# Conditioning of two transformer blocks: steps of two weight chunks with one turning product, moved from the attention levels into dense layers

## The chip, the cores and the metric

The kernel runs on one NeuronCore of a Trainium2 chip. The metric is the device time of one execution in microseconds (us); three runs are given, and one further execution was profiled. TensorE is called PE below, VectorE DVE, ScalarE ACT, GpSimd POOL and the DMA-issuing SyncE SP.

## The reference

One input of 256 tokens by 1024 features passes two blocks of layers. The first block has a state-space branch (SSD, 32 heads in four groups, both directions), a pooling branch and a routed expert layer. The second block has two layers: feed-forward, attention, feed-forward. The attention of layer 0 is a chunked gated linear attention (GLA) beside a dense latent attention (MLA), that of layer 1 a neighbourhood attention.

What the change touches is the conditioning. Every layer scales, shifts and gates its activations with vectors that come from a small condition `c` (and `c_ctx` for the context tokens) by a very wide product:

```python
mod_l = jax.nn.silu(c) @ ada_w[l] + ada_b[l]        # (1, 1024) @ (1024, 9216), for l = 0, 1
mod_c = jax.nn.silu(c_ctx) @ ada_w[l] + ada_b[l]
# the first block: silu(c) @ w_ada + b_ada, (1, 1024) @ (1024, 6144), and the same for c_ctx
```

So 6144 + 2 x 9216 columns of 1024 rows are read from HBM (96 MB), and each is used for four row vectors only. Everything is float32. The results are needed one column per feature on the partitions: `mod1[128, 48, 2]` and `mod2[l][128, 72, 2]`.

## The kernel before

**Weights.** All weights pass a ring of three slots in SBUF (`RAW`, `NSLOT` = 3, 1 MB each). SP loads them in the order of a plan (`Sync.load`): load j waits until the user of load j-3 is done. A weight of a dense layer is *split* for accuracy: ACT copies it rounded into `HR`, DVE subtracts this from the raw one into `LR` (`Scalar.cut`, `Vector.cut`), and each dense product is three products (`prod`). Its raw slot is free when DVE's subtraction is done. A conditioning chunk is not split: PE reads it out of `RAW`, and the slot is free when PE has used it. `HR` and `LR` have three slots too, numbered by the same j.

Each engine runs its own program in a written order. ACT and DVE split weights only inside `take()`, which counts each weight of the plan, conditioning chunks too:

```python
def take(self):
    j = super().take()
    self.cut(j + 2)
    return j
```

So at the moment when ACT (or DVE) takes weight j it splits everything up to place j+2 of the plan, and waits for its landing if need be, before anything else of its program goes on. `tiles()` takes one weight, lets the caller work on its 128-feature tiles, and then makes a conditioning step where `bg` is true; `linear_pe` (L447) does the same on PE.

**A conditioning step** (`conditioning_pe`, `_act`, `_dve`) uses one chunk, 256 columns of 1024 rows. `K.CS[:, k, :]` holds the four condition vectors for rows 128k to 128k+127, padded to 32 columns. PE makes eight products with `CS[:, k, :]` stationary and the 256 columns moving, the one for k into the partitions 32(k%4) to 32(k%4)+31 of one bank: four column tiles of the array, side by side, each with a quarter of the sum over k. ACT copies this [128, 256] bank to `mrow`. In the next step PE turns it: `mrow` (two halves of 128 columns) is stationary, and `quarters` [128, 4], which adds the four quarters, moves. DVE scales, adds the bias and writes two tiles of `mod`. A float32 product shows in the trace as two weight loads and two matmuls.

**Jobs.** `first` has 8 chunks and runs ahead of everything. `later` (16) and `ada2[0]` (36) run one after the other from the input projection on: one step after each of its 13 weights (`xbc_pe`), then, in the SSD groups (`ssd_pe`, `ssd_act`, `ssd_dve`), one step at every second of the 21 places q of each of four groups. `ada2[1]` (36) runs in layer 0 of the second block: one step after the weight `glr`, one in each of six state updates, two in each of 14 *levels* of the GLA (`gla_pe`), the last in the first places of the latent attention. The first feed-forward network (`ffn_pe`, weights `f1i` layer 0) and the others have none. In a feed-forward network each pair of 128-feature tiles uses a gate weight and an up weight; ACT applies SiLU, DVE multiplies, ACT rounds the product and DVE takes the remainder.

A level of the GLA is 16 products of 64 x 128 by 64 x 128 float32 (`pairs`), for which DVE, ACT and POOL prepare the operands one level ahead in two buffers, and four predicated copies by DVE out of the banks.

Of the kernel before, what the change touches and what calls it, by code (L numbers as in the profile page):

```python
# [113 lines left out]
class Ring:  # L114


    def __init__(self, name, sems, raws):
        self.name, self.sems, self.raws, self.plan, self.first = name, sems, raws, [], {}
        self.depth = len(raws)
# [58 lines left out]
class Tensor(Engine):  # L178
# [39 lines left out]
    def weights(self, name, lead, row, kt, col, cols, split, runs=False):  # L218


        K, j = self.K, self.take()
        spec = (name, lead, row, kt, col, cols, split, runs)
        if len(self.ring.plan) == j:
            self.ring.plan.append(spec)
        assert self.ring.plan[j] == spec, (j, spec)

        def view(t):
            return t[:, 0:kt * cols].rearrange("p (k n) -> p k n", k=kt)

        if split:  # L230
            return j, Split(view(K.HR[:, j % NSLOT, :]), view(K.LR[:, j % NSLOT, :]))
        return j, view(self.ring.raw(j))
# [41 lines left out]
class Vector(Elementwise):  # L274
# [8 lines left out]
    def cut(self, upto):  # L283

        K, ring = self.K, self.ring
        while self.ncut <= min(upto, len(ring.plan) - 1):
            j = self.ncut
            name, lead, row, kt, col, cols, split, runs = ring.plan[j]
            if split:
                n = kt * cols  # L290
                self.wait_ge(*ring.landed(j))
                self.wait_ge(*K.act.of("hi", ring.name, j))
                if j >= NSLOT:
                    self.wait_ge(*K.pe.of("w", ring.name, j - NSLOT))
                self.tt(K.LR[:, j % NSLOT, 0:n], ring.raw(j)[:, 0:n], K.HR[:, j % NSLOT, 0:n].bitcast(F32),
                        SUB).then_inc(*K.dve("lo", ring.name, j))
            self.ncut += 1
# [10 lines left out]
class Scalar(Engine):  # L308
# [11 lines left out]
    def cut(self, upto):  # L320

        K, ring = self.K, self.ring
        while self.ncut <= min(upto, len(ring.plan) - 1):
            j = self.ncut
            name, lead, row, kt, col, cols, split, runs = ring.plan[j]
            if split:
                n = kt * cols
                self.wait_ge(*ring.landed(j))
                if j >= NSLOT:
                    self.wait_ge(*K.pe.of("w", ring.name, j - NSLOT))  # L330
                self.act(K.HR[:, j % NSLOT, 0:n], ring.raw(j)[:, 0:n],
# [153 lines left out]
def conditioning_pe(T, K, job, s):  # L485
# [3 lines left out]
    if s:  # L489
# [5 lines left out]
        for q in range(2):  # L495
            r = T.mm(b[:, 4 * q:4 * q + 4], K.mrow[c % 2][:, q * 128:q * 128 + 128], K.quarters[:, :], True, True)
        r.then_inc(*pe("turned", c))
    if s < job.n:
        c = job.base + s
        j, w = T.weights(job.name, job.lead, 0, 8, job.order[s] * 128, 256, False)  # L500
        T.wait_ge(*T.ring.landed(j))
# [7 lines left out]
        pe.note("w", T.ring.name, j)  # L509
# [14 lines left out]
def conditioning_dve(V, K, job, s):  # L524
    pe, dve = K.pe, K.dve
    if s:
        c, at = job.base + s - 1, job.order[s - 1]
        x = K.ps("turned", c)[:, 0:8].rearrange("p (q c) -> p q c", q=2)
        V.wait_ge(*pe.of("turned", c))
        V.stt(job.dst[:, at:at + 2, :], x[:, :, job.v0:job.v0 + 2], 0.5 if at // 8 in job.half else 1.0,  # L530
              job.bias[:, at:at + 2].unsqueeze(2).broadcast_to([128, 2, 2]), MUL, ADD).then_inc(*dve("mod", c))
        K.free(dve, "turned", c)
    if s < job.n:
        V.take()
# [135 lines left out]
class Kern:  # L670
    def __init__(self, nc, dram, out, ctx):
# [31 lines left out]
        self.quarters = sb("quarters", [128, 4], F32)  # L703
        self.mrow = [sb(f"mrow{i}", [128, 256], F32) for i in range(2)]
# [3 lines left out]
        self.later = Job("w_ada", None, range(16, 48, 2), 0, self.v("b_ada", 0, 48), self.mod1, (), 8)  # L708
        self.ada2 = [Job("ada_w", i, range(0, 72, 2), 2, self.v("ada_b", 72 * i, 72), self.mod2[i], half, 24 + 36 * i)
# [67 lines left out]
def setup_dve(V, K):  # L777

    dve, q = K.dve, K.quarters[:, :]
    V.fill(K.CS[:, :, :], 0.0).then_inc(*dve("cs zero"))  # L780
    V.wait_ge(K.loaded["first"], 32)
    V.tt(q, K.ident[:, 0:4], K.ident[:, 32:36], ADD).then_inc(*dve())
    for i in (64, 96):
        V.wait_ge(*dve.last)
        V.tt(q, q, K.ident[:, i:i + 4], ADD).then_inc(*dve("quarters"))
# [99 lines left out]
def xbc_act(S, K):  # L885
# [3 lines left out]
    for k in range(8):  # L889
        if k % 2 == 0:  # L890
            S.step(2 if k else 3)
        scaled_act(S, K, "h1", k, K.X[:, k, :], 512, o.sc, o.sh, o.tmp, [dve.of("mod", k // 2 * 2 + 1)])
# [50 lines left out]
def xbc_dve(V, K):  # L943
    o, pe, dve, act = K.one, K.pe, K.dve, K.act
    V.jobs = [K.first]
    for k in range(8):
        if k % 2 == 0:
            V.step(2 if k else 3)
# [58 lines left out]
def ssd_pe(T, K):  # L1007
# [28 lines left out]
    for g in range(4):  # L1036
# [23 lines left out]
        for q in range(16 + LAG):  # L1060
# [8 lines left out]
            if q % 2 == 1:  # L1069
# [7 lines left out]
def ssd_act(S, K):  # L1077
    o, pe, dve, act = K.one, K.pe, K.dve, K.act
    for g in range(4):
# [14 lines left out]
        for q in range(16 + LAG):  # L1094
# [9 lines left out]
            if q % 2 == 1:  # L1104
# [4 lines left out]
def ssd_dve(V, K):  # L1109
    o, pe, dve, act = K.one, K.pe, K.dve, K.act  # L1110
    V.wait_ge(K.loaded["tri"], 32)
    for g in range(4):
# [27 lines left out]
        for q in range(16 + LAG):  # L1140
# [15 lines left out]
            if q % 2 == 1:  # L1156
# [1211 lines left out]
def ffn_pe(T, K, f, job=None):  # L2368
    pe, dve, act, n, tag = K.pe, K.dve, K.act, f.n, f.tag
    ready = row_ready(K, tag + "h")  # L2370
    for first, cnt, down in f.passes:
        for m0 in range(first, first + cnt, 2):
# [23 lines left out]
            pe.note("w", T.ring.name, j)  # L2396
        T.wait_ge(*act.of(tag, "hi", first + cnt - 1))
# [10 lines left out]
def ffn_act(S, K, f, job=None):  # L2408
    pe, dve, act, n, tag = K.pe, K.dve, K.act, f.n, f.tag
    meet(S, K, f.prev)  # L2410
    for first, cnt, down in f.passes:
        for m in range(first, first + cnt):
# [12 lines left out]
            S.act(f.B.hi[:, m - first, 0:n], f.pr[:, i, 0:n], ACT.Copy).then_inc(*act(tag, "hi", m))  # L2425
        for m in tiles(S, cnt, 8, bg=False):
# [8 lines left out]
def ffn_dve(V, K, f, job=None):  # L2435
    pe, dve, act, n, tag = K.pe, K.dve, K.act, f.n, f.tag
    meet(V, K, f.prev)
    for first, cnt, down in f.passes:
        for m in range(first, first + cnt):
# [5 lines left out]
            if m > 1:  # L2445
# [6 lines left out]
                 SUB).then_inc(*dve(tag, "lo", m))  # L2452
        for m in tiles(V, cnt, 8, bg=False):
# [114 lines left out]
def gla_pe(T, K):  # L2568
# [55 lines left out]
    for n, (lv, d) in enumerate(o.levels):  # L2624
# [3 lines left out]
        T.step(2)  # L2628
# [29 lines left out]
def gla_act(S, K):  # L2658
# [48 lines left out]
    for n in range(6):  # L2707
        if n < 5:
            decayed(n + 1)
        S.step()  # L2710
# [8 lines left out]
    for n in range(14):  # L2719
        if n < 13:  # L2720
            referred(n + 1)
        S.step(2)
# [34 lines left out]
def gla_dve(V, K):  # L2757
# [56 lines left out]
    for n, (d, at, tt) in enumerate(o.states):  # L2814
# [7 lines left out]
        V.step()  # L2822
# [33 lines left out]
    for n, (lv, d) in enumerate(o.levels):  # L2856
# [10 lines left out]
        V.step(2)  # L2867
# [50 lines left out]
def latent_pe(T, K):  # L2918
# [43 lines left out]
    for n in range(19):  # L2962
# [6 lines left out]
        T.step()  # L2969
# [21 lines left out]
def latent_act(S, K):  # L2991
# [34 lines left out]
    for n in range(19):  # L3026
# [9 lines left out]
        S.step()  # L3036
# [17 lines left out]
def latent_dve(V, K):  # L3054
# [35 lines left out]
    for n in range(19):  # L3090
# [6 lines left out]
        V.step()  # L3097
# [224 lines left out]
def tensor_program(T, K):  # L3322
# [3 lines left out]
    T.wait_ge(*K.dve.of("quarters"))  # L3326
# [180 lines left out]
```

## Time and profile before

| | us |
|---|---|
| three runs | 3545.93, 3556.88, 3560.36 (median 3556.88) |
| the profiled execution | 3546.53 |
| its span | 3544.7 |
| PE busy | 3238.3 (91%) |
| DVE, ACT, POOL busy | 1424.9, 1096.5, 302.6 |
| mean granted clock of PE | 0.929 of 2.4 GHz |

The span is what the profiler saw between the first and the last instruction; 1.8 us of the execution's time lie around it. In a timeline row the columns are start, duration, engine, line, operation, output and inputs, count of merged instructions, and in brackets how long the engine had been idle and what released it. Every matmul's record has a fixed latency behind its streaming, so the durations of neighbours overlap; the distance of starts is the pace. All products go through one helper, so one line (L188) stands for them all, and they are told apart by tiles and shapes. The PE clock has two levels, 1.2 and 2.4 GHz; a granted clock between them is a mean over a stretch.

### The profile page before, as it was taken

The numbers are of one execution on the slowest core, as the hardware profiler recorded it, in microseconds if no ns is written. First come the engines' busy times: TensorE is split into PE (matmuls) and PEld (weight loads), VectorE is DVE, ScalarE is ACT, GpSimd is POOL, SyncE is SP. The second block draws the span as 40 slices with busy tenths as digits, with TensorE's granted clock in tenths as the row PEclk, the third lists the DMA queues.
The fourth block names the chain that finished last, engine by engine and source line by source line (L and its number), as shares of the span: only waits on it lengthen the run. The fifth ranks groups of instructions, "written<-read, shape, count | busy, mean of one in ns | idle before, by whom it ended". The sixth has DMA issues, their size and how long they took to land.

```text
span 3544.7 us, 40927 instructions
## 1 busy us (share of the span) xinstructions
PE 3238.3 (91%) x17468; PEld 2447.9 (69%) x17468; DVE 1424.9 (40%) x2099; ACT 1096.5 (31%) x1579; POOL 302.6 (9%) x309
## 2 busy tenths in 40 slices
PE   6989999869999978999889988899989999897898
PEld 4755579855555547787677755687868787683898
DVE  4643445532222224233473345433334332426554
ACT  4432245222222223222431122422223222424443
POOL 0012344100000001000102100100001000300000
PEclk9979899969999999999995589999999999999999
DMA  6545465449999952232335512223222232320353
GB/s 213 166 143 178 155 196 155 131 181 383 389 392 389 396 199 95 83 107 72 101 108 167 166 41 72 70 82 100 84 82 92 85 104 76 131 84 0 114 176 103
DMA packets 415209, 537.16 MB, mean 152 GB/s; under 512 B 14340, under 2 KB 389924, under 8 KB 390308
## 3 DMA queue, kind: packets, MB, share of 16 engines
q1 hardware_dynamic: 415012, 534.38, 44.1%
q8 instruction: 142, 2.33, 0.3%
q14 instruction: 55, 0.45, 0.0%
HBM read 533.30 MB, written 1.05 MB: 151 GB/s over the span
## 4 chain that ended last, share of the span: by engine, by line
PE 84%; DVE 8%; ACT 4%; issue 2%; DMA 1%; SPq 0%; POOL 0%; DVEq 0%; ACTq 0%; POOLq 0%
PE ps L188 82%; PE ps L187 2%; DVE ar L243 2%; ACT ar L313 2%; DVE LR L243 1%; DVE ar L259 1%; ACT HR L313 1%; DMA RAW<-in_w_in 1%; PE ps L194 0%; DVE ar L262 0%; DVE ar L253 0%; DVE ar L249 0%; ACT arf1i L313 0%; ACT AH L313 0%; DVE X L243 0%
## 5 line engine op out<-in xcount | busy, mean ns | idle before, releaser
L188 PE MATMUL ps<-AH,HR 128*128 128x512 f32 (+1 forms) x2552 | 900.0, 353 | 64.1 <-DVE AL L243 40.0
L188 PE MATMUL ps<-AL,HR 128*128 128x512 f32 (+1 forms) x2552 | 886.2, 347 | 0.0
L188 PE MATMUL ps<-AH,LR 128*128 128x512 f32 (+1 forms) x2552 | 885.3, 347 | 0.0
L243 DVE TENSOR_TENSOR LR<-RAW,HR 128x2048 fp32r<-128x2048 f32 (+3 forms) x232 | 485.3, 2094 | 595.2 <-ACT HR L313 589.5
L313 ACT ACTIVATE HR<-RAW 128x2048 fp32r<-128x2048 f32 (+3 forms) x232 | 404.4, 1745 | 764.9 <-PE ps L188 663.0
L188 PEld LDWEIGHTS ps<-AH,HR 128*128 128x128 f32 x2552 | 490.7, 192 | 139.3 <-ACT arf1i L313 19.9
L188 PEld LDWEIGHTS ps<-AL,HR 128*128 128x128 f32 x2552 | 490.9, 192 | 59.7 <-issue 1.9
L188 PEld LDWEIGHTS ps<-AH,LR 128*128 128x128 f32 x2552 | 490.3, 192 | 58.6
L188 PE MATMUL ps<-ar 64*128 64x128 f32 (+9 forms) x1318 | 319.4, 408 | 61.1 <-ACT ar L313 26.8
L188 PEld LDWEIGHTS ps<-ar 64*128 64x128 f32 (+2 forms) x1318 | 209.8, 226 | 157.3 <-issue 54.7
L249 POOL TENSOR_SCALAR X<-X 128x512 f32<-128x512 f32 (+2 forms) x50 | 83.9, 1705 | 2268.9 <-ACT AH L313 1635.0
L253 DVE SCALAR_TENSOR_TENSOR X<-ps,mod,X 128x256 f32<-128x256 f32 x152 | 67.5, 480 | 322.8 <-PE ps L188 311.1
L243 POOL TENSOR_TENSOR ar<-ar 128x384 f32<-128x384 f32 (+5 forms) x138 | 142.6, 1038 | 373.5 <-PE ps L188 131.1
L313 ACT ACTIVATE ar<-ar 128x384 f32<-128x384 f32 (+7 forms) x208 | 112.6, 555 | 164.7 <-DVE ar L249 53.7
L188 PE MATMUL ps<-BHf1i,HR 128*128 128x512 f32 x352 | 147.1, 418 | 11.6 <-DVE BLf1i L243 11.6
L188 PE MATMUL ps<-RAW,CS 128*32 128x256 f32 x1536 | 149.0, 524 | 8.8 <-DMA RAW<-in_w_ada 8.8
L313 ACT ACTIVATE ar<-ps 128x256 f32<-128x256 f32 (+4 forms) x190 | 89.3, 476 | 201.7 <-PE ps L188 190.4
L188 PE MATMUL ps<-BHf1i,LR 128*128 128x512 f32 x352 | 142.0, 403 | 0.0
L188 PE MATMUL ps<-BLf1i,HR 128*128 128x512 f32 x352 | 141.9, 403 | 0.0
L313 ACT ACTIVATE ar_few<-ps 128x512 f32<-128x512 f32 x64 | 47.0, 734 | 286.6 <-PE ps L188 286.6
L188 PE MATMUL ps<-BHf2i,HR 128*128 128x512 f32 (+1 forms) x352 | 124.4, 354 | 9.6 <-DVE BLf2i L243 9.6
L188 PEld LDWEIGHTS ps<-quarters,mrow 128*128 128x128 f32 x384 | 72.2, 263 | 72.9 <-issue 41.4
(181 smaller groups left out, 3931.1 us busy)
## 6 DMA issues: line engine op xcount, KB each, us to landing
RAW<-in_ada_w SPq DMA_DIRECT2D x72, 1024.0 KB, 5.0
RAW<-in_f1i SPq DMA_DIRECT2D x44, 1024.0 KB, 5.1
RAW<-in_f2i SPq DMA_DIRECT2D x44, 1024.0 KB, 5.0
RAW<-in_w_in SPq DMA_DIRECT2D x32, 1024.0 KB, 5.5
RAW<-in_w_ada SPq DMA_DIRECT2D x24, 1024.0 KB, 8.0
RAW<-in_w_eu SPq DMA_DIRECT2D x17, 1024.0 KB, 10.1
HF<-in_w_ed SPq DMA_DIRECT2D x17, 1024.0 KB, 8.7
LF<-in_w_eu SPq DMA_DIRECT2D x17, 1024.0 KB, 10.0
```

The costliest lines, as they stand in the source:

```text
L187: return self.e.matmul(o, w, x, start=start, stop=stop, skip_group_check=True)
L188: return self.e.matmul(o, w, x, start=start, stop=stop)
L243: return self.e.tensor_tensor(o, a, b, op) if self.e else NOTHING
L249: return self.e.tensor_scalar(o, a, s1, None, o1)
L253: return self.e.scalar_tensor_tensor(out=o, in0=a, scalar=s, in1=b, op0=o1, op1=o2) if self.e else NOTHING
L259: return self.e.reciprocal(x, x) if self.e else NOTHING
L313: return self.e.activation(o, a, f, **k) if self.e else NOTHING
```

## The change

A step now uses two chunks (four tiles of 128 features). For each k, four products with `CS[:, k, :]` stationary go to the four column tiles; each moves the 128 columns of its own feature tile, and each sums over all eight k. The bank is [128, 128], one per pair of chunks. ACT copies 128 columns. One product turns it: `mrow` is stationary, and a strided view of the identity, 16 columns, moves; it picks the four condition rows of each feature tile. `quarters` is gone. DVE writes `mod` in two instructions. A job has half as many steps, so steps in the SSD groups are at every fourth place q, and in the latent attention at every second.

`HR` and `LR` are numbered by the count of split weights instead of the place in the plan. `take()` is as it was; a step of ACT or DVE calls it twice.

Steps are moved: none in the six state updates and the 14 levels of the GLA; one after each pair of tiles of every feed-forward network. In effect they fall in the first one, `f1i` layer 0, as only there a job is open.

```diff
 class Ring:
+    def add(self, spec):
+        self.nth.append(len(self.splits))
+        if spec[6]:
+            self.splits.append(len(self.plan))
+        self.plan.append(spec)
+    def half(self, j):
+        n = self.nth[j]
+        return n % NSLOT, self.splits[n - NSLOT] if n >= NSLOT else None
 Job:
-        self.n = len(order)
+        self.n = len(order) // 2
 Vector.cut, Scalar.cut:
-                if j >= NSLOT:
-                    self.wait_ge(*K.pe.of("w", ring.name, j - NSLOT))
+                i, last = ring.half(j)
+                if last is not None:
+                    self.wait_ge(*K.pe.of("w", ring.name, last))
 conditioning_pe:
-        for q in range(2):
-            r = T.mm(b[:, 4 * q:4 * q + 4], K.mrow[c % 2][:, q * 128:q * 128 + 128], K.quarters[:, :], True, True)
-        r.then_inc(*pe("turned", c))
+        T.mm(b[:, 0:16].rearrange("p (j c) -> p j c", j=4), K.mrow[c % 2][:, :],
+             K.ident[:, :].rearrange("p (j c) -> p j c", j=4)[:, :, 0:4], True, True).then_inc(*pe("turned", c))
-        j, w = T.weights(job.name, job.lead, 0, 8, job.order[s] * 128, 256, False)
+        for at in job.order[2 * s:2 * s + 2]:
+            j, w = T.weights(job.name, job.lead, 0, 8, at * 128, 256, False)
         for k in range(8):
-            q = 32 * (k % 4)
-            r = T.mm(b[q:q + 32, 0:256], K.CS[:, k, :], w[:, k, :], k < 4, k >= 4)
+            for t in range(4):
+                x = ws[t // 2][1][:, k, t % 2 * 128:t % 2 * 128 + 128]
+                r = T.mm(b[32 * t:32 * t + 32, 0:128], K.CS[:, k, :], x, k == 0, k == 7)
 conditioning_act (and _dve the same):
         S.take()
+        S.take()
-        S.act(K.mrow[c % 2][:, :], K.ps("row", c)[:, 0:256], ACT.Copy).then_inc(*act("row", c))
+        S.act(K.mrow[c % 2][:, :], K.ps("row", c)[:, 0:128], ACT.Copy).then_inc(*act("row", c))
 ssd_pe, ssd_act, ssd_dve:
-            if q % 2 == 1:
+            if q % 4 == 3:
                 T.step()
 ffn_pe, after each up weight (ffn_act and ffn_dve: after each odd tile m):
+            T.step()
 gla_pe, gla_act, gla_dve, in each state update and in each level:
-        T.step()
-        T.step(2)
 latent_pe, latent_act, latent_dve:
-        T.step()
+        if n % 2:
+            T.step()
...
```

## Rows read from the trace of the kernel before

**Rows 1.** The page: busy times, the chain by engine, the conditioning loads.
```profile
PE 3238.3 (91%) x17468; PEld 2447.9 (69%) x17468; DVE 1424.9 (40%) x2099; ACT 1096.5 (31%) x1579; POOL 302.6 (9%) x309
...
PE 84%; DVE 8%; ACT 4%; issue 2%; DMA 1%; SPq 0%; POOL 0%; DVEq 0%; ACTq 0%; POOLq 0%
...
RAW<-in_ada_w SPq DMA_DIRECT2D x72, 1024.0 KB, 5.0
```

**Rows 2.** The chain of waits, 77 to 215 us: start, us, what.
```profile
77.24 26.49 PE ps L188 x136
...
104.25 87.22 PE ps L188 x476
...
202.06 7.48 PE ps L188 x48
...
213.34 1.27 PE ps L194 x6
```

**Rows 3.** Timeline of ACT in the input projection.
```profile
140.30 0.60 ACT L313 ACTIVATE ar<-ps 128x512 f32<-128x512 f32 x1 [1.52 <-PE ps L188]
140.94 0.82 ACT L313 ACTIVATE ar<-ar,vec 128x512 f32<-128x512 f32 x1
```

**Rows 4.** Timeline of DVE in the input projection.
```profile
74.81 2.29 DVE L243 TENSOR_TENSOR LR<-RAW,HR 128x2048 fp32r<-128x2048 f32 x1 [1.98 <-ACT HR L313]
...
139.13 6.27 DVE L253 SCALAR_TENSOR_TENSOR ar<-ar,vec 128x512 f32<-128x512 f32 x8
...
149.36 2.29 DVE L243 TENSOR_TENSOR LR<-RAW,HR 128x2048 fp32r<-128x2048 f32 x1 [3.76 <-ACT HR L313]
```

**Rows 5.** Timeline of PE in SSD group 1, at the low and the full clock.
```profile
304.62 1.94 PE L188 MATMUL ps<-RAW,CS 128*32 128x256 f32 x16
...
315.64 0.61 PE L188 MATMUL ps<-quarters,mrow 128*128 128x4 f32 x4
...
316.18 0.59 PEld L188 LDWEIGHTS ps<-RAW,CS 128*32 128x32 f32 x16
316.18 1.07 PE L188 MATMUL ps<-RAW,CS 128*32 128x256 f32 x16
```

**Rows 6.** Windows: us, then PE, PEld, DVE, ACT, POOL busy, PEclk, DMA share, GB/s.
```profile
287.40:349.10 61.70, 57.10 (x361) 33.06 (x360) 24.72 (x69) 18.42 (x45) 19.86 (x24) 0.89 0.53 171
...
1479.08:1487.00 7.92, 7.92 (x28) 6.29 (x28) 1.76 (x1) 0.50 (x1) 0.00 (x0) 0.78 0.36 101
...
2146.30:2189.40 43.10, 38.45 (x188) 22.87 (x188) 28.40 (x78) 14.26 (x46) 0.00 (x0) 1.00 0.13 43
```

**Rows 7.** Timeline of ACT at the last conditioning chunks of the SSD.
```profile
467.47 1.91 ACT L313 ACTIVATE HR<-RAW 128x2048 fp32r<-128x2048 f32 x1 [2.00 <-DMA RAW<-in_w_in]
```

**Rows 8.** Timeline of ACT, DVE and PE in the first feed-forward network.
```profile
1389.18 0.60 ACT L313 ACTIVATE arf1i<-ps 128x512 f32<-128x512 f32 x1 [3.45 <-PE ps L188]
...
1389.82 0.69 DVE L243 TENSOR_TENSOR arf1i<-arf1i,ps 128x512 f32<-128x512 f32 x1 [3.36 <-ACT arf1i L313]
...
1390.54 0.64 ACT L313 ACTIVATE BHf1i<-arf1i 128x512 fp32r<-128x512 f32 x1 [0.75 <-DVE arf1i L243]
1391.08 1.90 ACT L313 ACTIVATE HR<-RAW 128x2048 fp32r<-128x2048 f32 x1
...
1479.08 0.47 PE L188 MATMUL ps<-BHf1i,HR 128*128 128x512 f32 x1 [2.89 <-DVE BLf1i L243]
```

**Rows 9.** The chain of waits, from the first feed-forward network to the levels' end.
```profile
1479.08 178.06 PE ps L188 x768
...
1853.12 9.33 PE ps L188 x52
...
1875.63 12.14 PE ps L188 x72
...
2027.95 49.13 PE ps L188 x226
```

**Rows 10.** Timeline of PE in one level of the GLA.
```profile
1903.80 6.51 PE L188 MATMUL ps<-ar 64*128 64x128 f32 x32
```

More of the change, by code:

```diff
@@ L223, in weights @@
         if len(self.ring.plan) == j:
-            self.ring.plan.append(spec)
+            self.ring.add(spec)
         assert self.ring.plan[j] == spec, (j, spec)
@@ L328, in cut @@
                 self.wait_ge(*ring.landed(j))
-                if j >= NSLOT:
-                    self.wait_ge(*K.pe.of("w", ring.name, j - NSLOT))
-                self.act(K.HR[:, j % NSLOT, 0:n], ring.raw(j)[:, 0:n],
+                i, last = ring.half(j)
+                if last is not None:
+                    self.wait_ge(*K.pe.of("w", ring.name, last))
+                self.act(K.HR[:, i, 0:n], ring.raw(j)[:, 0:n],
                          ACT.Copy).then_inc(*K.act("hi", ring.name, j))
@@ L526, in conditioning_dve @@
     if s:
-        c, at = job.base + s - 1, job.order[s - 1]
-        x = K.ps("turned", c)[:, 0:8].rearrange("p (q c) -> p q c", q=2)
+        c = job.base + s - 1
+        x = K.ps("turned", c)[:, 0:16].rearrange("p (q c) -> p q c", q=4)
         V.wait_ge(*pe.of("turned", c))
-        V.stt(job.dst[:, at:at + 2, :], x[:, :, job.v0:job.v0 + 2], 0.5 if at // 8 in job.half else 1.0,
-              job.bias[:, at:at + 2].unsqueeze(2).broadcast_to([128, 2, 2]), MUL, ADD).then_inc(*dve("mod", c))
+        for i, at in enumerate(job.order[2 * s - 2:2 * s]):
+            V.stt(job.dst[:, at:at + 2, :], x[:, 2 * i:2 * i + 2, job.v0:job.v0 + 2],
+                  0.5 if at // 8 in job.half else 1.0, job.bias[:, at:at + 2].unsqueeze(2).broadcast_to([128, 2, 2]),
+                  MUL, ADD).then_inc(*dve("mod", c))
         K.free(dve, "turned", c)
     if s < job.n:
+        V.take()
         V.take()
@@ L702, in __init__ @@
         self.CS = sb("CS", [128, 8, 32], F32)
-        self.quarters = sb("quarters", [128, 4], F32)
-        self.mrow = [sb(f"mrow{i}", [128, 256], F32) for i in range(2)]
+        self.mrow = [sb(f"mrow{i}", [128, 128], F32) for i in range(2)]
         self.banks = [ctx.enter_context(nc.psum_tensor(f"ps{i}", [128, 512], F32)) for i in range(8)]
@@ L707, in __init__ @@
         self.first = Job("w_ada", None, (0, 8, 2, 10, 4, 12, 6, 14), 0, self.v("b_ada", 0, 48), self.mod1, (), 0)
[L708 to L709 removed]
+        self.later = Job("w_ada", None, range(16, 48, 2), 0, self.v("b_ada", 0, 48), self.mod1, (), 4)
+        self.ada2 = [Job("ada_w", i, range(0, 72, 2), 2, self.v("ada_b", 72 * i, 72), self.mod2[i], half, 12 + 18 * i)
                      for i in range(2)]
@@ L777, in setup_dve @@
 def setup_dve(V, K):
-    dve, q = K.dve, K.quarters[:, :]
+    dve = K.dve
     V.fill(K.CS[:, :, :], 0.0).then_inc(*dve("cs zero"))
     V.wait_ge(K.loaded["first"], 32)
[L782 to L785, printed above, removed]
     for key, n in (("b_ada", 1), ("ada_b", 2)):
@@ L890, in xbc_act @@
         if k % 2 == 0:
-            S.step(2 if k else 3)
-        scaled_act(S, K, "h1", k, K.X[:, k, :], 512, o.sc, o.sh, o.tmp, [dve.of("mod", k // 2 * 2 + 1)])
+            S.step(1 if k else 2)
+        scaled_act(S, K, "h1", k, K.X[:, k, :], 512, o.sc, o.sh, o.tmp, [dve.of("mod", k // 2)])
     S.jobs = [K.later, K.ada2[0]]
@@ L947, in xbc_dve @@
         if k % 2 == 0:
-            V.step(2 if k else 3)
+            V.step(1 if k else 2)
         scaled_dve(V, K, "h1", k, 512, o.tmp)
@@ L3035, in latent_act @@
             K.free(act, "msc", n)
-        S.step()
+        if n % 2:
+            S.step()
         if n >= 3:
```

31 lines of the change are left out of this document (18 added, 13 removed).

## The prediction

> **What bounds the kernel now.** I read the page first: PE is busy for 91% of the span and makes 84% of the chain that ended last, so PE's own time and PE's waits are the end; ACT and DVE, at 31% and 40%, matter only where PE waits for them [rows 1]. Next the chain in order of time. In the input projection it is PE without a break: 87.22 us for 476 matmuls, seven periods of 68 (48 of a dense weight, 20 of a conditioning step), 12.46 us each [rows 2]. The first feed-forward network is unbroken too: 768 matmuls in 178.06 us [rows 9]. In the GLA levels the chain is again PE, in pieces of 12.14 us with ACT's copy of `mrow` between them, thirteen alike [rows 9]. Last, the timelines of ACT and DVE, to see when they split the next weight, because this change moves that moment.
>
> **A step by itself.** Now, at the full clock, the turn takes 0.54 us (to the start of what follows) and the row product 1.07 us: 1.6 us a chunk, 3.2 a pair [rows 5]. So a dense weight is 12.46 - 1.6 = 10.9 us. At the low clock the row product alone is 1.94 [rows 5]. After: the turn has two of its four loads and matmuls, 0.3 us for the pair. The row product has 16 groups of four instead of 8, each with half the columns. Four groups of 256 columns take 1.07 us with some 0.2 of latency, 0.21 each; halved 0.11. The 16 loads of a chunk span 0.59, 0.15 a group, and don't halve [rows 5]. If the columns set the pace a pair is 1.9 us, if the loads do 2.6. I take 2.3, with the turn 2.6: the pair saves 0.6 us at the full clock. The larger matter is where steps stand.
>
> A rule of the Trainium skill speaks against this product: loads of array tiles that share their row group don't run beside a matmul in flight ("TensorE: Matmul & The Clock Gate", section "What overlaps and what doesn't"). All four tiles here span the 128 rows. Before, the 16 loads are over in 0.59 us of 1.07, so part of them does run beside matmuls, against the rule as it stands; by it the pair would be the dearer one of rival D.
>
> **Levels and state updates (gain).** A level's own products take 6.51 us at the low clock [rows 10]; with two steps the level is 12.14 + 0.39 + gaps = 12.69 (14 of them and their exit, from 1853.12 to 2027.95, are 174.8 us) [rows 9]. What is late next? DVE, ACT and POOL prepare a level in 4 to 5 us by their rows' sizes while PE makes another one, so PE stays the bound: 14 x 6.44 = 90 us. Gain 85. Should the clock rise without the row products, PE's part would halve and DVE's four copies, two products and a wait for ACT decide, about 5.4 us a level: gain 99. At least 75, if each level adds a 0.7-us wait. The clock stayed low under 95% busy, so I take 85. The six state updates have their steps mostly beside DVE and ACT: gain 3 (0 to 10).
>
> **SSD (gain).** The job `later` and `ada2[0]` are 26 pairs now. Thirteen go with the 13 weights of the input projection (26 chunks, formerly 13), so groups 0 and 1 hold five pairs each, group 2 three, group 3 none. A group of 61.7 us has ten chunks, at a mean clock of 0.89 [rows 6], about three at the low clock (3 us) and seven at 1.6: 20 us. Group 3 gains 19, group 2 20 less three pairs of 2.6 = 12, groups 0 and 1 about 5 each. Nothing else is near PE there (DVE 24.7, POOL 19.9 of 61.7). Sum 40 (25 to 50). The old ending has ACT blocked at its last chunks until a raw weight lands, since `take()` splits two places ahead [rows 7]; that block stays and moves to group 2: 0.
>
> **Input projection (loss).** This is the decisive step. The plan was weight, chunk, weight, chunk: taking a weight split the next one, place j+2, a whole weight ahead. Now it is weight, chunk, chunk, weight: the next one is at j+3, and is split only when the *step* takes its first chunk. ACT and DVE reach the step after their work on both tiles. Let T be the end of a weight's last matmul. ACT's copy 0.60 and tap 0.82 [rows 3], DVE's four convolution terms 6.27/2 = 3.14, two small writes of `mod` 0.3, then `LR` 2.29 [rows 4]; ACT's `HR`, 1.9, is done meanwhile. With 0.2 of hand-overs PE restarts at T + 7.5. PE's step of 2.6 lies inside this, and only the step is hidden by it. Such a queue is visible once before: `LR` at 74.81 comes behind the whole decay computation, and PE starts its weight at 77.24 [rows 4, 2].
> Each such gap also leaves PE idle for over 4 us. After a gap of 2.89 us that ends at 1479.08 [rows 8] the next 7.92 us had a mean clock of 0.78: 1.7 us lost [rows 6]. So a weight costs 10.9 + 7.6 + 1.7 = 20.2, ten of them 202. The first starts at 77.2, since now it, and not the second, is the one split behind the decays. The two of 256 columns: 7.48 for 48 matmuls after a gap [rows 2], then 6.0 of waiting by the same chain with half columns (0.4 + 0.6 + 2.1 + 0.3 + 2.3 and hand-overs), then 7.4 and the old tail of 3.8: 24.8. The SSD starts at 77.2 + 202 + 24.8 = 304 instead of 213.3 [rows 2]: 91 us later. If the gap is 2 us shorter and costs no clock, 55; 105 if the later writes of `mrow` add to it.
>
> **First feed-forward network (loss).** The same mechanism: gate, up, chunk, chunk, gate. From T: SiLU 0.60, DVE's product 0.69, the rounded copy 0.64, `HR` 1.90 [rows 8], `LR` 2.29 [rows 4], hand-overs 0.3: 6.5 us. PE's step is inside. Eleven pairs of tiles have a step. At nine a gate weight follows: 6.5 + 1.7 for the clock = 8.2, 74 us. At two the down weights follow, where PE waits for 2.89 us already [rows 8]; `HR` and `LR` of 1536 columns make that 2.8 more: 6. Sum 80 (50 to 90). The up weight's slot is freed by the row product; it lands 5.0 us later [rows 1] and is split some 14 us after T, before its turn at 17.
>
> **GLA's entry (loss).** The step after `glr` makes ACT and DVE wait for the weight whose slot the row product has just freed: 2.6 + 5.0 + 1.9 + 2.3 = 11.8 us after `glr`, instead of 0.6 + 1.9 + 2.3 = 4.8, ahead of the first decay on DVE: 7 us. Two more subtractions of 2.29 that lay behind the levels are now split before them: 5. Sum 12 (4 to 16).
>
> **Latent attention (loss).** Six pairs and the last turn instead of one chunk and a turn. PE is busy for 38.45 of 43.1 us there [rows 6], so there is little cover: 6 x 2.6 - 4 = 12, and 5 for ACT waiting for an `eout` weight at the last step, less 2: 15 (3 to 28).
>
> **The start.** Eight chunks in four steps: fewer turns, but two slots are refilled at once, and 1 MB takes 5.0 us to land [rows 1]. The two cancel: 0 (-3 to 6). `quarters`, the smaller copies, the empty steps in the other networks: 0, off the chain.
>
> **Sum.** -85 - 3 - 40 + 91 + 80 + 12 + 15 = +70 us. The profiled execution took 3546.5 us, span 3544.7: 3616.5. It lies 10 below the median of the three runs, 3556.9; a median after may lie as far above, so I give 3620, between the two bases.
>
> **The rivals.**
> A, the forecast: 3616. 55%; its own range 3585 to 3650.
> B, faster: the dense layers cover the steps, so that the split comes in time, as it does today for every weight in the projection. For it: `LR` at 149.36 is ready some 3 us before use. Against: the place j+3 is outside the look-ahead of two. Then a pair costs its 2.6: the projection ends at 77.2 + 10 x 13.5 + 18 = 230, +17; the network +29; sum 17 + 29 - 85 - 3 - 40 + 12 + 15 = -55: 3491. It decides when the 21 gaps cost under 4.9 us each all told, instead of about 8 (a sum of 171 against 101 to break even). 17%.
> C, milder: the clock doesn't fall after the gaps (21 x 1.7 = -36), or rises in the levels (-14): 3567 to 3603. 18%; half of it within 0.5% of the median.
> D, the loads stand alone: a pair's 16 groups cost 0.11 + 0.15 each, 4.4 with latency and turn, 1.8 more in the 19 pairs that nothing hides, and 1 more where the clock is low: 3616 + 45 = 3661. 10%.
>
> **How the numbers follow.** A change of 0.5% is 17.8 us; runs of this kernel differ by 0.4%. Slower by more: A, D and half of C, 73%. Within: half of C and the tip of B, 11%. Faster: 16%. The range of 3545 to 3670 leaves out B and the far side of D.
>
> **What would show it.** In the projection, PE idle before each dense weight, released by DVE's `LR`, with a period near 18 to 20 us instead of 12.46; in the network the same idle after each up weight, 4 us and more; levels of 6.4 us; the SSD's last group near 42 us; 32 row matmuls a chunk. If PE shows no waits for `LR` in the dense layers, the forecast is wrong and B holds; if levels keep over 9 us, the gain is missing and the result is worse than D.

## The result

| | before | after |
|---|---|---|
| median of the runs, us | 3551.4 (4 runs, 3532.8 to 3560.4) | 3634.6 (4 runs, 3623.8 to 3639.4) |
| the profiled execution | 3546.5 | 3623.8 |
| its span | 3544.7 | 3622.0 |
| mean granted clock | 0.929 | 0.922 |

The ratio of the two is 1.0237, with a 95% interval of 1.0187 to 1.0287: the change makes the kernel 83 us slower by the medians, 77 by the two profiled executions. The forecast was 3620, from a sum of +70.

The page of the profile after, beside [rows 1] (busy times, the chain by engine, the group of the first dense product, the conditioning loads):

```profile
PE 3173.0 (88%) x18716; PEld 2463.4 (68%) x18716; DVE 1424.5 (39%) x2096; ACT 1070.9 (30%) x1531; POOL 302.6 (8%) x309
...
L200 PE MATMUL ps<-AH,HR 128*128 128x512 f32 (+1 forms) x2552 | 919.7, 360 | 182.0 <-DVE LR L256 120.1
...
RAW<-in_ada_w SPq DMA_DIRECT2D x72, 1024.0 KB, 7.6
```

PE is busy for 65 us less and the span is 77 us longer, so PE waits for 143 us more. The second line names who it waits for: ahead of the first product of each dense weight PE idles for 182.0 us in all, and 120.1 of them end with DVE's `LR`. In the kernel before, that group had 64.1 us of idle time. The median conditioning load lands 7.6 us after its issue instead of 5.0. Two are now issued 0.4 us apart, and in the latent attention the first of two lands after 5.0 to 5.8 us and the second after 7.6 to 8.7.

The chain in the input projection, one whole period (start, us, what), where [rows 2] had 87.22 us of PE without a break:

```profile
108.94 0.61 ACT ar L327
...
110.49 0.77 DVE ar L266
...
112.86 0.77 DVE ar L266
...
113.72 0.15 DVE mod L266
113.88 2.21 DVE LR L256
...
116.22 12.97 PE ps L200 x48
...
129.21 0.61 ACT ar L327
```

Read it as a loop. PE ends a weight; ACT copies and takes its tap; DVE makes four convolution terms and writes `mod`; only then does it make `LR` of the next weight, and PE starts again 7.3 us after it stopped. The period is 20.3 us. PE's own step lies in the wait (timeline of PE; the bracket is the idle time and what ended it):

```profile
108.74 0.29 PE L200 MATMUL ps<-ident,mrow 128*128 128x16 f32 x2
108.96 1.95 PE L200 MATMUL ps<-RAW,CS 128*32 128x128 f32 x64
116.22 0.77 PE L200 MATMUL ps<-AH,HR 128*128 128x512 f32 x1 [5.31 <-DVE LR L256]
```

The first feed-forward network has the same loop after each up weight. The chain there, to be read beside [rows 8] and the unbroken 178.06 us of [rows 9]:

```profile
1450.41 0.61 ACT arf1i L327
...
1451.04 0.70 DVE arf1i L256
...
1451.76 0.63 ACT BHf1i L327
1452.39 1.81 ACT HR L327
...
1454.29 2.30 DVE LR L256
...
1456.73 24.28 PE ps L200 x96
```

What the gaps do to the clock is in the windows of these two stretches of matmuls, and of two levels of the GLA (us, then busy us of PE, PEld, DVE, ACT, POOL, then PEclk, DMA share, GB/s):

```profile
116.22:129.19 12.97, 12.97 (x50) 10.61 (x50) 3.02 (x4) 2.03 (x4) 0.00 (x0) 0.85 0.43 138
1456.73:1481.01 24.28, 24.28 (x98) 19.90 (x98) 3.67 (x3) 3.31 (x4) 0.00 (x0) 0.90 0.41 132
2048.00:2059.50 11.50, 11.50 (x67) 11.50 (x66) 8.43 (x13) 2.11 (x2) 5.73 (x5) 0.50 0.00 0
```

After 5.3 us without a matmul the next 48 take 12.97 us instead of 10.9, and in the network after 4.3 us the next 96 take 24.28 instead of 22.3. In the levels PE is never idle and the granted clock is the low level all the same. The levels' part of the chain, beside the last two rows of [rows 9], is one piece:

```profile
2003.38 128.57 PE ps L200 x643
```

DVE's copies mark the period of a level, 5.7 us (timeline of DVE; before, 12.7):

```profile
2048.00 3.23 DVE L281 COPY_PREDICATED ar<-ar,ps 128x512 f32<-128x512 uint32 x4
...
2053.72 3.25 DVE L281 COPY_PREDICATED ar<-ar,ps 128x512 f32<-128x512 uint32 x4
```

In the latent attention the chain now passes through landings, ahead of three of the six pairs and of one output weight:

```profile
2200.43 5.82 DMA RAW<-in_ada_w
...
2240.53 5.28 DMA RAW<-in_ewo
```

PE has other products in these times: it stands idle for 0.4 to 0.9 us before the three pairs, and once for 8.1 us, when that output weight is split. The stage as a whole, before and after (windows):

```profile
2077.08:2260.66 183.58, 149.41 (x564) 88.90 (x565) 92.83 (x157) 53.45 (x100) 0.68 (x1) 0.90 0.19 59
2131.95:2341.27 209.32, 167.26 (x938) 105.49 (x939) 94.21 (x169) 55.19 (x105) 0.68 (x1) 0.87 0.33 107
```

The account by stage, each from the start times of the same event in both chains:

| stage | forecast | measured | event that ends it, before and after |
|---|---|---|---|
| start and input projection | +91 | +91.3 | first SSD products, 213.34 and 304.61 |
| SSD | -40 | -45.5 | merge, 478.11 and 523.89 |
| merge, branches, experts | 0 | +7.0 | first network, 1344.00 and 1396.76 |
| first network | +80 | +83.1 | first GLA product, 1741.28 and 1877.14 |
| GLA's entry and state updates | +12 - 3 | +14.4 | levels, 1853.12 and 2003.38 |
| levels | -85 | -95.4 | latent attention, 2077.08 and 2131.95 |
| latent attention | +15 | +25.7 | second network, 2260.66 and 2341.27 |
| the rest | 0 | -3.3 | end |
| sum | +70 | +77.3 | |

One of these numbers depends on the execution. The last of the four SSD groups has no conditioning product in any kernel with pairs, and PE's 131 matmuls there are the same in all of them; yet it takes 35.0 us in some profiles and up to 50.9 in others, with a higher or a lower granted clock. Windows of it, first in the changed kernel, then in the kernel with the steps back in the levels (below), whose program is the same up to there:

```profile
488.80:523.90 35.10, 31.27 (x132) 18.21 (x130) 20.93 (x50) 12.95 (x32) 19.96 (x24) 0.90 0.00 0
490.60:541.40 50.80, 47.09 (x131) 24.85 (x129) 20.82 (x50) 12.71 (x32) 19.79 (x24) 0.60 0.00 0
```

So 16 us of a difference between two profiles can lie there without a cause in the edit. The profiled execution of the changed kernel has the short one.

### The profile page after: what moved, and what is told of

The parts are those of the page before. It is cut to its first block, busy times and chain, and to the rows that moved or that the text cites. A ratio compares the mean times of both kernels' runs of the same rounds, so it can differ in the third digit from the quotient of the medians.

```text
span 3622.0 us, 43384 instructions
## 1 busy us (share of the span) xinstructions
PE 3173.0 (88%) x18716; PEld 2463.4 (68%) x18716; DVE 1424.5 (39%) x2096; ACT 1070.9 (30%) x1531; POOL 302.6 (8%) x309
## 4 chain that ended last, share of the span: by engine, by line
PE 80%; DVE 10%; ACT 5%; DMA 2%; issue 2%; POOL 0%; SPq 0%; DVEq 0%; ACTq 0%; POOLq 0%
PE ps L200 78%; DVE LR L256 2%; ACT ar L327 2%; PE ps L199 2%; DVE ar L256 2%; ACT HR L327 1%; DVE ar L266 1%; DVE ar L272 1%; DMA RAW<-in_w_ada 1%; DMA RAW<-in_ada_w 1%; ACT arf1i L327 1%; PE ps L206 0%; ACT AH L327 0%; DVE ar L275 0%; DVE X L256 0%
## 5 line engine op out<-in xcount | busy, mean ns | idle before, releaser
L200 PE MATMUL ps<-AH,HR 128*128 128x512 f32 (+1 forms) x2552 | 919.7, 360 | 182.0 <-DVE LR L256 120.1
L200 PE MATMUL ps<-AL,HR 128*128 128x512 f32 (+1 forms) x2552 | 902.8, 354 | 0.0
L200 PE MATMUL ps<-AH,LR 128*128 128x512 f32 (+1 forms) x2552 | 900.7, 353 | 0.0
L200 PEld LDWEIGHTS ps<-AH,HR 128*128 128x128 f32 x2552 | 501.7, 197 | 261.1 <-issue 131.4
L200 PEld LDWEIGHTS ps<-AL,HR 128*128 128x128 f32 x2552 | 502.7, 197 | 62.6 <-issue 1.9
L200 PEld LDWEIGHTS ps<-AH,LR 128*128 128x128 f32 x2552 | 500.7, 196 | 62.6
L200 PE MATMUL ps<-RAW,CS 128*32 128x128 f32 x3072 | 105.9, 296 | 28.2 <-DMA RAW<-in_w_ada 22.9
L256 DVE TENSOR_TENSOR arf1i<-arf1i,ps 128x512 f32<-128x512 f32 x44 | 30.2, 687 | 246.3 <-ACT arf1i L327 246.3
```

Of the source, the lines that this page charges most:

```text
L200: return self.e.matmul(o, w, x, start=start, stop=stop)
L256: return self.e.tensor_tensor(o, a, b, op) if self.e else NOTHING
```

## Experiments

The theory after the result: in projection and network PE waits because the next dense weight is at place j+3, and is cut only in the step, behind ACT's and DVE's work on both tiles; where the conditioning product runs makes little difference. Rivals: the 64 small products and loads are dear by themselves; or the chunks' loads take the time. Ratios are to runs of the kernel before on the same chip; where a stage is told, it is from the profiled executions, between the same events as in the account above. The marker for the projection's end is a group of five DVE operations early in the SSD (224.1 before, 314.9 after); the same group opens each of the four SSD groups.

**Cut one place further.** Only the look-ahead of the changed kernel is altered: to j+3 where j and j+3 are both split weights and the last user of that half of `HR` and `LR` comes before j.

```diff
 Ring:
+    def upto(self, j):
+        x = j + 3
+        if x < len(self.plan) and self.plan[x][6] and self.plan[j][6]:
+            last = self.half(x)[1]
+            if last is None or last < j:
+                return x
+        return j + 2
 Vector.take, Scalar.take:
-        self.cut(j + 2)
+        self.cut(self.ring.upto(j))
```

> The changed kernel with one edit: when ACT or DVE takes a split weight j, it also splits place j+3 if that is a split weight whose HR/LR half was last used before j. Nothing is left out. Theory (the look-ahead of two places is the loss): the weight after a pair of chunks is split a whole weight earlier, so PE's waits for LR in the input projection and in the first feed-forward network go. Period in the projection 13.3 us (10.9 + 2.4) instead of 20.4, the first of its weights starts near 57 instead of 75, SSD starts near 217 instead of 305 (-87); network 9 gaps of 8.2 become 2.4 (-52). Total 3624 - 139 = 3485. Rival 1 (the gaps come from landing times or PE's own step, not from the place of the split): within 20 us of 3624. Rival 2 (half of it: ACT now waits for landings at the start of a weight, three loads a weight): 3540.

Measured: 3497.8 us, ratio 0.9858 (0.9831 to 0.9885): 137 us below the changed kernel and 57 below the kernel before. The network gave more than its share: it is 67 us shorter than in the changed kernel, where 52 were expected (480.4 and 413.6 us; 397.3 in the kernel before, so 16 of the 83 us stay, for eleven pairs). Another 6 us fell in the branches and experts. The projection gave 58 us, not 87. Its chain shows why (kernel with the earlier cut):

```profile
98.20 9.82 DMA RAW<-in_w_in
...
108.04 1.93 ACT HR L336
...
110.06 2.29 DVE LR L265
...
114.22 11.12 DMA RAW<-in_w_in
125.36 1.92 ACT HR L336
127.37 2.31 DVE LR L265
129.69 8.37 DMA RAW<-in_w_in
```

With weight, chunk, chunk in a ring of three, every dense weight uses the same raw slot: it can be loaded only when DVE has cut the last one, then lands in some 10 us, is copied in 1.9 and subtracted in 2.3. The ten dense weights have a mean period of 15.3 us; PE's own 10.9 + 2.2 = 13.1 isn't reached. A new bound, which the late cut had covered. It is read from the chain; a ring of four slots was not tried.

**The late cut alone, in the kernel before.**

```diff
 Vector.take, Scalar.take (kernel before):
-        self.cut(j + 2)
+        self.cut(j + 1)
```

> The kernel before with one edit: ACT and DVE split one place ahead (j+1) instead of two. Nothing is left out. Theory: with weight, chunk, weight, chunk this puts the next weight outside the look-ahead just as the change did: the projection's period goes from 12.46 to 10.9 + 7.6 + 1.7 = 20.2 for 12 weights, +90 us, SSD start near 303; the networks have no chunks between their weights and stay. Total 3547 + 90 to 100 = 3642. Rival (the loss in the changed kernel comes from two chunks at once, their loads or the longer step): within 15 us of the kernel before.

Measured: 3675.4 us, ratio 1.0342 (1.0323 to 1.0362), +120 us. Its chain in the projection is that of the changed kernel, with the old products and one chunk a step:

```profile
93.78 2.30 DVE LR L243
...
96.22 12.81 PE ps L188 x48
...
109.05 0.61 ACT ar L313
...
113.84 2.30 DVE LR L243
```

The period is 20.1 to 20.5 us, and the marker stands at 317.2 instead of 224.1: +93, as in the changed kernel (+91). So neither the form of the product nor the second chunk makes the loss in the projection; the moment of the cut does. The total came out 33 us above the forecast, because other phases lose a cover too: in the profile 18 us between the first network's end and the levels, and 30 from the second network on. I had priced the projection only. Against that the SSD is 15 us shorter than in the kernel before, at a mean granted clock of 0.87 instead of 0.83 with the same products.

**The row product made twice**, in the changed kernel; the second overwrites the first.

```diff
 conditioning_pe:
-        for k in range(8):
+        for k in list(range(8)) * 2:
```

> The changed kernel with each row product of a pair made twice (the second overwrites the first). Theory (in the projection and in the first network the time is set by landing and cutting the next dense weight, so the product lies in a wait): 1.95 us more for each pair show only where nothing waits, in the 13 pairs of the scan and partly in the 6 of the latent attention, +25 to +40 us: 3660 to 3675 us. Rival (the product stands on the path everywhere): 48 x 1.95 = +94 us: 3728 us.

Measured: 3657.3 us (3646.3 to 3664.7), 23 above the changed kernel by the medians and 41 by the profiled executions (their spans are 3662.9 and 3622.0). The median is just under the forecast's range. By stage in the profiles: +2 by the projection's marker, +24 in the three SSD groups with pairs (174.0 us in the changed kernel, 197.9 here), +13 in the latent attention, within 3 in the GLA's entry and in the levels. In the last SSD group, where there is no pair, it is +16: the clock's chance told of above. The branches and experts are 7 us shorter. The first network is even 11 us shorter: PE's longer product leaves it idle for 2.6 to 2.7 us before `LR` instead of 4.3, and the next 96 matmuls take 23.7 us instead of 24.3. So the product costs nothing wherever PE waits for `LR`, and pays about its 1.95 us where it doesn't. The size of the total is uncertain by the spread between executions; that it is far below +94 isn't.

**The old product, with the earlier cut**: eight groups a chunk with 256 columns each, four turns, the copy of 512 columns into a single `mrow`.

```diff
 conditioning_pe (kernel with the earlier cut):
-        for k in range(8):
-            for t in range(4):
-                x = ws[t // 2][1][:, k, t % 2 * 128:t % 2 * 128 + 128]
-                r = T.mm(b[32 * t:32 * t + 32, 0:128], K.CS[:, k, :], x, k == 0, k == 7)
+        for i in range(2):
+            for k in range(8):
+                q = 32 * (k % 4)
+                r = T.mm(b[q:q + 32, 256 * i:256 * i + 256], K.CS[:, k, :], ws[i][1][:, k, :], k < 4, k >= 4)
```

> As ahead, with the row product and the turn of the kernel before, still two chunks a step (bank of 512 columns, four turning products with quarters, ACT copies 512 columns, one mrow buffer instead of two). Nothing is left out. It shows what the new product is worth where nothing hides it. Trace of the changed kernel: turn and row product of a pair 0.22 + 1.95 us at the full clock, old ones 1.08 + 2 x 0.9 + 0.2 = 3.1. Theory: 48 pairs minus a few hidden ones, 0.9 us each and more at the low clock: 45 us slower than ahead. Rival (the loads keep the new product from being shorter, the gain is only the turn): 20 us slower. Rival 2: within 5 us.

Measured: 3543.0 us (3514.4 to 3559.3 in ten runs), ratio 0.9953: 45 above the kernel with the earlier cut, with a wide spread. In the profiles the three SSD groups with pairs are 24 us longer and the network 7; the projection is equal (markers 256.8 and 256.5), as it waits for landings. The last SSD group is 14 longer, by the clock's chance. The timeline of PE shows where a pair's gain lies, first at the low and then at the full clock:

```profile
402.87 1.87 PE L209 MATMUL ps<-quarters,mrow 128*128 128x4 f32 x8
404.67 3.64 PE L209 MATMUL ps<-RAW,CS 128*32 128x256 f32 x32
...
416.55 1.05 PE L209 MATMUL ps<-quarters,mrow 128*128 128x4 f32 x8
417.54 1.93 PE L209 MATMUL ps<-RAW,CS 128*32 128x256 f32 x32
```

The old row product of two chunks takes 1.93 us, the new one 1.95, and at the low clock 3.64 and 3.59: nothing is gained there. The turn is what became shorter, from 0.99 us to 0.22 up to the next start, and from 1.80 to 0.54 at the low clock. So a pair gains 0.75 us at the full clock and 1.3 at the low one, all of it by the turn. The mechanism of the first rival, that only the turn gains, is the right one, though its 20 us were too few: the medians give 45, or 0.9 us for each of 48 pairs. The clock's chance and the single `mrow` may hold part of that; they weren't told apart.

**No steps in the latent attention.**

```diff
 latent attention, PE, ACT and DVE (kernel with the earlier cut):
-        if n % 2:
-            T.step()
```

> As ahead, and without the steps in the latent attention: the last six pairs then fall into the second feed-forward network, where a step after each pair of tiles exists already. Nothing is left out. Theory (in the latent attention two slots are refilled at once and only two places n later both are wanted, so PE waits some 5 us for a landing at each pair): the latent attention loses its 26 us on the kernel before, and its old step's 4; six pairs cost 2.4 each in the network: 30 - 15 = 15 us below ahead, 3470. Rival (the attention's time is PE's own products and its chain with DVE, the pairs cost the same everywhere): equal to ahead within 5 us.

Measured: 3536.7 us (3528.8 to 3543.8), ratio 0.9958: 39 worse than its base where 15 better were expected. In the profiles 20 of 42 us lie between the levels and the second network and 16 in the last SSD group, where the code is the same (50.9 us at a granted clock of 0.60); how much of the 39 is the edit's is not settled. That it doesn't gain is a miss, and of my reading: the open pairs fall into the next loop that makes steps, the attention's output product, whose four weights take 10.9 us each. There each pair stands before a dense weight that has not landed (chain of this kernel):

```profile
2152.65 9.95 DMA RAW<-in_ewo
...
2162.62 1.92 ACT HR L336
...
2174.26 10.05 DMA RAW<-in_ewo
```

A step left out is a step elsewhere.

**The steps back in the levels**, in the changed kernel: none in the network, one pair in each of 14 levels.

```diff
 ffn_pe (and _act, _dve):
-            T.step()
 gla_pe, one level (and _act, _dve):
         pairs(n, o.KQ[n % 2], o.KQ[n % 2])
+        T.step()
```

> The changed kernel with the steps out of the levels undone: none inside the first networks, one pair in each of the fourteen levels. Theory: the first network gets back its 83 us, the latent attention its 26 us (no pair is left for it), and the levels take 14 x 4.5 us = +63 us: 3634 - 83 - 26 + 63 = 3588 us. Rival (the pairs in the levels cost what the old steps cost there, 6.8 us a level, 95 us in all): 3620 us. Rival 2 (the 83 us are not of the steps but of the network's loads): 3670 us or more.

Measured: 3587.8 us (3583.3 to 3593.3), ratio 1.011 (1.0079 to 1.014). The total is that of the theory, but partly by luck. In the profiles the network is 85 us shorter (83 expected), the levels 41 longer (63 expected: 2.9 us a pair and not 4.5), and the latent attention only 6 shorter (26 expected), since one pair behind `glr` and 14 in the levels leave three of the 18 and the last turn for it, which I had counted as none. The last SSD group is 16 us longer by its clock. The pairs in the levels cost less than expected as the granted clock rose there, to a mean of 0.82 from 1932 to 2066 us: the levels' own 448 matmuls were busy for 59.9 us instead of 80.9. It confirms that the move into the network costs its 83 us, and that the levels would have taken the pairs for 41. The projection's +91 is still in it.

**Half of it: a step in every second level, with the earlier cut**. These seven steps are the last six pairs and the last turn, so that none is left for the latent attention.

```diff
 gla_pe, one level (and _act, _dve; kernel with the earlier cut):
         pairs(n, o.KQ[n % 2], o.KQ[n % 2])
+        if n % 2:
+            T.step()
```

> The kernel with the next pair's weights cut earlier, and one pair of conditioning back in every second of the fourteen attention levels, so that none is left for the latent attention. Theory (a pair beside dense work pays for the landing of two weights at once, in the levels it pays only its own products at the low clock): latent attention and its landings -25 us, seven pairs in the levels at 3.9 us of row product and 0.6 us of turn = +31 us, so 3504 us beside 3498 of the kernel it starts from. Rival 1 (the levels leave room for it, since their PE waits between products): +0 in the levels, so 3473 us. Rival 2 (a pair in a level waits for its landings too, 5 us each time): +66 in the levels, so 3539 us.

Measured: 3488.4 us (3481.6 to 3507.5), ratio 0.9848 (0.9808 to 0.9887): between theory and rival 1. In the profile the levels are 9.4 us longer and not 31, the latent attention 17 shorter. The levels' own products ran faster, as the granted clock was higher. Windows over the levels, first of the kernel with the earlier cut alone:

```profile
1915.00:1960.00 45.00, 45.00 (x240) 44.01 (x240) 32.52 (x46) 9.11 (x9) 17.39 (x13) 0.51 0.00 1
```

then with the steps in them:

```profile
1890.00:1910.00 20.00, 17.69 (x228) 16.38 (x228) 14.79 (x25) 3.54 (x5) 9.23 (x7) 0.83 0.52 168
1910.00:1930.00 20.00, 17.51 (x200) 16.66 (x200) 14.14 (x22) 4.57 (x6) 9.94 (x7) 0.92 0.67 212
```

and PE's timeline in the latter, with a level behind a stop of 2.31 us, the pair at the low clock, two levels, and the next pair at the full one:

```profile
1900.95 4.82 PE L209 MATMUL ps<-ar 64*128 64x128 f32 x32 [2.31 <-POOL ar L265]
...
1906.24 3.59 PE L209 MATMUL ps<-RAW,CS 128*32 128x128 f32 x64
1909.76 6.83 PE L209 MATMUL ps<-ar 64*128 64x128 f32 x64
...
1916.85 1.95 PE L209 MATMUL ps<-RAW,CS 128*32 128x128 f32 x64
```

The row product takes 3.59 us at the low clock and 1.95 at the full one, and the 64 matmuls of the two levels behind it 6.83 instead of 11.5. With the pairs PE is less busy (about 88% against 100%), and the full clock is granted more often. All 448 of the levels' matmuls take 59.0 us busy instead of 80.9.

**The two best kernels side by side**, on one chip.

> The kernel with the earlier cut once more, beside the next one on the same chip: 3498 us, as measured.

> The same with seven pairs moved from the latent attention into every second attention level. Theory (its profile puts the pairs at 1.3 us each in the levels, where the granted clock rises from 0.50 to 0.83 and more, and the latent attention 17 us shorter): 10 us below the kernel beside it, 3488 us. Rival (the two medians of separate jobs differ by chance): equal within 3 us.

Measured: 3505.8 us (3503.6 to 3519.3; ratio 0.9873, 0.9851 to 0.9895) and 3493.7 us (3485.2 to 3504.3; ratio 0.9841, 0.9822 to 0.9861). The second is 12 us lower, and was 9 lower in the first runs, on two chips; the intervals of the ratios still overlap, so the difference is likely and its size is not settled. Both beat the kernel before by more than 1%; the better one is some 60 us below it.

## Why the prediction came out as it did

**Input projection, +91 forecast, +91.3 measured.** The decisive step held in its parts: ready at T + 7.3 (forecast 7.5), DVE's `LR` as releaser, the clock's 2.1 us (forecast 1.7), a period of 20.3 (20.2). The first weight starts at 75.25 instead of 77.2 and the ten take 204.4 us instead of 202, which cancel. The late cut in the kernel before, by itself, shows the cause: +93.

**First network, +80 and +83.1.** A gap of 6.3 us (6.5) and 24.28 us for 96 matmuls instead of 178.06 / 8 = 22.3 [rows 9]: 2.0 for the clock (1.7). Undoing the steps there gave back 85.

**Levels, -85 and -95.4: the sign right, the size off by the low side's pace.** I took 6.44 us a level, from 6.51 us for 32 matmuls [rows 10] less an overlap. That row stood between steps. (Of the chain's pieces there twelve, and not thirteen, are alike.) By the groups of the two traces the same 448 matmuls of the levels were busy for 91.1 us before and 80.9 after, though one takes 0.43 us in both; alone they follow each other more closely, 32 in 5.7 us. What had spread them the traces don't separate. The clock stayed low, as I chose, and rival C's half for the levels fell. That it could rise with pairs in the levels, at every second one, I didn't see: in the kernel before, two old steps a level left it low (12.7 us a level).

**SSD, -40 and -45.5: near by luck.** Between the markers the four groups changed by -14, -8, +1 and -25 us, where the forecast had -5, -5, -12 and -19. The last is the short group told of above; with the 50.8 us of other executions of the same instructions it is -9 and the SSD some -30. The kernel before has one profile, and its clock there may have varied as well. In the third group (its 62.9 us are no shorter than before) the term that I had put at 0 shows: ACT waits 6.4 us for the landing of `in_w_in`, and PE then stands idle for 8.6 us. The pair itself takes 0.22 + 1.95 = 2.2 us, where I took 2.6 for fear of the loads, which gives 5 us more for thirteen pairs.

**The product itself.** I had placed the row product between 1.9 (columns set the pace) and 2.6 (loads do). It is the former: with half as many loads the old one takes as long, 1.93 us for a pair. My 0.6 us a pair were 0.8 gained by the turn less 0.2 for a dearer row product; it isn't dearer, so the pair saves 0.75 to 1.0 us, all of it by the turn. The loads of the same pair as above, in the timeline of PE's weight loads after:

```profile
108.96 1.69 PEld L200 LDWEIGHTS ps<-RAW,CS 128*32 128x32 f32 x64
```

They span 1.69 us of the product's 1.95, beside the matmuls. This goes against the Trainium skill's rule that loads of tiles in one row group don't run beside a matmul in flight ("TensorE: Matmul & The Clock Gate", section "What overlaps and what doesn't"); here the measurement decides, and rival D fell.

**GLA's entry, +12 and, with the states' -3, +14.4.** ACT waits 5.17 us for `in_ewi` and then splits it, as the step said (timeline of ACT after):

```profile
1903.32 1.91 ACT L327 ACTIVATE HR<-RAW 128x2048 fp32r<-128x2048 f32 x1 [5.17 <-DMA RAW<-in_ewi]
```

By the start of the last dense weight ahead of the updates 6.8 us are lost, of 7 forecast. The stretch from the first state transpose to the levels is 4.2 us longer (25.95 and 30.14 us) where I had 3 shorter: its mean granted clock was 0.91 with the steps and is 0.50 without them. The last 3.4 lie between.

**Latent attention, +15 and +25.7: this term was mis-sized.** I had 12 for PE's time and 3 for a wait. PE is busy for 17.9 us more (the pairs and turns take 16.4 us, with the first pair at the low clock, where one old chunk and its turns took 3.5; the rest lies in the other products, at a mean clock of 0.87 instead of 0.90), and idle for 7.9 us more; among its waits are 2.1 us for the landings of three pairs and one of 8.1, until the output weight that lands 5.3 us after its issue is split. With the earlier cut, the latent attention without its pairs was 17 us shorter in the profile.

**Branches and experts, 0 and +7.** Not forecast. The chain after has an 8.45-us wait at 704.01 for the landing of `w_branch_b`; what makes it later was not tried. With the row product made twice the stage was as long as in the kernel before (865.8 and 865.9 us), so it may be chance.

**The rivals.** B (the dense layers cover the steps) needed the place j+3 inside the look-ahead, and the argument against it was just that it isn't. The kernel with the earlier cut is B made true: 3498 where B said 3491, though its projection is 33 us longer than before where B had 17, and its network 16 where B had 29. C fell by the clock of 0.85 and 0.90 after the gaps. D fell with the row product's 1.95 us. The median lies 14.6 above the forecast: 7.3 from the sum and 10.8 because the profiled execution after lies so far below its median, less the 3.5 that I had put on 3616.5 for this. The mechanism of the loss was right, and shown. That the sum came within 7 us is in part luck: +11 in the latent attention and +7 in the branches stand against -10 in the levels, and the last SSD group was the short one.

## What to carry to other kernels

When work is moved or regrouped in a stream of weights, count where the *next* prepared weight stands in the plan: a look-ahead counted in places has to grow with the group, or the preparation lands behind the consumer's own work and PE waits twice, once for it and once through the clock. Check at the same time which slot the next load needs: with a group as long as the ring, each weight waits for the one before it to be cut, and that is the bound left over here. When stages of two profiles are compared, look first for a stage whose instructions are the same in both: here one such stage differed by 16 us. A step is best put where PE's other work isn't waiting on loads, and steps left over fall into the next loop that makes steps, which is to be priced too.

## What the runs showed of the hardware

- Sixty-four loads and 64 matmuls in four column tiles, all on 128 rows, take 1.95 us at the full clock and 3.59 at the low one: 0.03 us for a load and its matmul of 128 columns, with the loads (1.69 us) beside the matmuls. Thirty-two loads and 32 matmuls of 256 columns take as long, 1.93 and 3.64 us.
- Small float32 products of 64 x 128 keep PE busy all the time (45.00 of 45.00 us) at a granted clock of 0.50; with a conditioning pair in every second level PE is less busy and has 0.83 to 0.92, and with one in each level a mean of 0.82; with the kernel before's two single chunks in each level it is 0.50 again. In the state updates the clock was 0.91 with steps and 0.50 without. What makes the difference was not settled: the pairs bring other shapes and also gaps of 2.3 us ahead of some levels.
- The same 131 matmuls of the last SSD group ran at a mean granted clock of 0.60 (50.8 us) in one execution and 0.90 (35.0 us) in another; what decides it is open.
- A stop of 4.3 to 5.3 us costs some 2.0 us in the next 48 to 96 matmuls of 512 columns, in the projection and the network alike.
- Of two 1-MB loads issued 0.4 us apart in the latent attention the first lands after 5.0 to 5.8 us and the second after 7.6 to 9.0; with three in turn around a cut weight 8.4 to 11.1 us of waiting were seen.
